# A decoder layer on eight cores: the first modulation's weights in four blocks of feature columns, and the first product taken pair by pair

### Which function is being tuned?

```python
mod = (silu(c) @ w_ada + b_ada).reshape(c.shape[0], 9, 1, D_MODEL)
h = x * (1 + mod[:, 1]) + mod[:, 0]
x = layer_norm(ALPHA * x + 0.5 * mod[:, 2] * swiglu(h, ffn1_wg, ffn1_wu, ffn1_wd), ln_g[0], ln_b[0])
h = x * (1 + mod[:, 4]) + mod[:, 3]
out, k_a, v_a, k_b, v_b = mixer(h)          # windowed attention with a relative bias
x = layer_norm(ALPHA * x + mod[:, 5] * out, ln_g[1], ln_b[1])
h = x * (1 + mod[:, 7]) + mod[:, 6]
x = layer_norm(ALPHA * x + 0.5 * mod[:, 8] * swiglu(h, ffn2_wg, ffn2_wu, ffn2_wd), ln_g[2], ln_b[2])
```

### What does the change do?

The weights of the first modulation come in four blocks. Block i holds, for all eight row tiles, the 256 columns of the shift and the 256 of the scale that belong to the feature tiles 2i and 2i + 1; it goes to a region of its own (two in the ring of the weight pieces, one in ROWS, one over ADAT and CB). Each block is two loads, and right behind it the load of its pair of input tiles; the first two weight pieces come behind the first block, and the load of CB waits for the last block's product. TensorE does a block's product as eight matmuls, two row tiles in each quarter of the partitions, and a matmul against GROUP_SUM adds the four quarters and turns the row at once, where four transposes stood. VectorE makes the modulation and the input tiles of that pair, and TensorE goes on to the first product of the pair before, with the chunks of the bias lines between. Weight piece 1's remainder moves from VectorE to GpSimd.

```diff
--- before.py
+++ after.py
@@ -182,7 +182,7 @@
 RINGS, RAWS = 6, 4
 
 
-BY_DVE = [q in (1, 2) or PIECES[q][0] == "w_q" and PIECES[q][1] in (2, 4, 6) or PIECES[q][0] == "w_k" and PIECES[q][1] < 3 for q in range(len(PIECES))]
+BY_DVE = [q == 2 or PIECES[q][0] == "w_q" and PIECES[q][1] in (2, 4, 6) or PIECES[q][0] == "w_k" and PIECES[q][1] < 3 for q in range(len(PIECES))]
 
 
 LAST_DOWN = PIECE_AT["ffn1_wd", FT - 2]
@@ -253,7 +253,8 @@
         G = [arena.at(f"G{i}", [P, 2, 2, T], F32R, at["G"] + 16 * T * i) for i in range(2)]
 
         HF = [arena.at(f"HF{g}", [P, KT, TG], F32, at["G"] + 16 * T * (1 - g)) for g in range(2)]
-        ADA4 = arena.at("ADA4", [P, KT, 2048], F32, at["H"])
+        ADA4 = [arena.at(f"ADA4_{i}", [P, KT, 512], F32, o) for i, o in enumerate(
+            (at["RING"] + 16 * D, at["RING"] + 32 * D, at["ROWS"], at["ADAT"]))]
         Whi = [arena.at(f"Whi{i}", [P, D], F32R, at["RING"] + 8192 * i) for i in range(RINGS)]
         Wlo = [arena.at(f"Wlo{i}", [P, D], F32R, at["RING"] + 8192 * i + 4096) for i in range(RINGS)]
         Whi += [arena.at(f"WhiL{i}", [P, D], F32R, at["ADAT"] + 8192 * i) for i in range(2)]
@@ -277,6 +278,7 @@
         CB = arena.at("CB", [P, 2, D], F32, at["CB"])
         RSTD = [arena.at(f"RSTD{g}", [P, TG], F32, at["RSTD"] + 4 * TG * g) for g in range(2)]
         modrow = arena.at("modrow", [P, 512], F32, at["RSTD"])
+        GROUP_SUM = arena.at("GROUP_SUM", [P, 32], F32, at["RSTD"] + 2304)
         modT = arena.at("modT", [P, MT, 2], F32, at["modT"])
         vecT = arena.at("vecT", [P, MT + 6 * KT], F32, at["vecT"])
         ident = arena.at("ident", [P, P], F32, at["ident"])
@@ -379,7 +381,7 @@
         c_in, rows_in, rel_in, cb_in = (sem(x) for x in ("c_in", "rows_in", "rel_in", "cb_in"))
         hot_in, x_in = [sem(f"hot_in{i}") for i in range(2)], [sem(f"x_in{i}") for i in range(4)]
         rel_hi, rel_lo, hot_set = sem("rel_hi"), sem("rel_lo"), sem("hot_set")
-        ada4_in = [sem(f"ada4_in{i}") for i in range(KT)]
+        ada4_in = [sem(f"ada4_in{i}") for i in range(4)]
         const_ready, silu_ready, silu_zero = sem("const_ready"), sem("silu_ready"), sem("silu_zero")
         line_mm, line_evac, lines_out, lines_spread = (sem(x) for x in ("line_mm", "line_evac", "lines_out", "lines_spread"))
         ada4_done, ada4_evac, ada4_turned = sem("ada4_done"), sem("ada4_evac"), sem("ada4_turned")
@@ -487,6 +489,8 @@
             act.wait_ge(raw_in[r], 16 * (RAW_USES[r].index(q) + 1))
             if q in (LAST_DOWN, LAST_DOWN + 1):
                 act.wait_ge(ada_used, NADA)
+            if 2 <= q < RINGS:
+                act.wait_ge(ada4_done, q // 2)
             if ring_before(q) is not None:
                 act.wait_ge(*used(ring_before(q)))
             act.activation(Whi[ring_slot(q)][:, :], RAW[r][:, :], ACT.Copy).then_inc(w_hi, 1)
@@ -529,16 +533,43 @@
         def prep_input(dve, n):
 
             a, b = A9[n][:, :, :], B9[n][:, :, :]
-            if n:
-                for i in (3 * n, 3 * n + 1):
-                    prep_step(dve, dve.tensor_tensor(mod(i), mod(i), vec(i * KT), ALU.add))
+            for i in (3 * n, 3 * n + 1):
+                prep_step(dve, dve.tensor_tensor(mod(i), mod(i), vec(i * KT), ALU.add))
             prep_step(dve, dve.tensor_scalar(a, mod(3 * n + 1), 1.0, None, ALU.add))
-            if n == 0:
-                prep_step(dve, dve.tensor_copy(b, mod(0)))
-                return
             prep_step(dve, dve.tensor_tensor(b, a, ln_b(n - 1), ALU.mult))
             prep_step(dve, dve.tensor_tensor(b, b, mod(3 * n), ALU.add))
             prep_step(dve, dve.tensor_tensor(a, a, ln_g(n - 1), ALU.mult))
+
+        def ada_row_dve(dve, i):
+            dve.wait_ge(ada4_done, i + 1)
+            need(dve, ada4_turned, i)
+            dve.tensor_copy(modrow[:, :], bank[7]).then_inc(ada4_evac, 1)
+
+        def ada_pair_dve(dve, i):
+
+            pair = slice(2 * i, 2 * i + 2)
+            both = modT[:, 0:2 * KT, :].rearrange("p (s k) n -> p s k n", s=2)[:, :, pair, :]
+            turned = bank[6][:, 8 * i:8 * i + 8].rearrange("p (s k n) -> p s k n", s=2, k=2)
+            added = vecT[:, 0:2 * KT].rearrange("p (s k) -> p s k", s=2)[:, :, pair].unsqueeze(3).to_broadcast([P, 2, 2, 2])
+            dve.wait_ge(ada4_turned, i + 1)
+            prep_step(dve, dve.tensor_tensor(both, turned, added, ALU.add))
+            dve.tensor_copy(B9[0][:, pair, :], modT[:, pair, :])
+            prep_step(dve, dve.tensor_scalar(A9[0][:, pair, :], modT[:, KT + 2 * i:KT + 2 * i + 2, :], 1.0, None, ALU.add))
+
+        def ada_mm_pe(pe, i):
+
+            pe.wait_ge(ada4_in[i], 32)
+            need(pe, ada4_evac, i)
+            for k in range(KT):
+                last = pe.matmul(bank[7][32 * (k % 4):32 * (k % 4) + 32, :], siluT[:, k, :], ADA4[i][:, k, :], start=(k < 4), stop=(k >= 4))
+            last.then_inc(ada4_done, 1)
+
+        def ada_turn_pe(pe, i):
+
+            pe.wait_ge(ada4_evac, i + 1)
+            for c in range(4):
+                last = pe.matmul(bank[6][:, 8 * i + 2 * c:8 * i + 2 * c + 2], modrow[:, c * P:(c + 1) * P], GROUP_SUM[:, 0:2], start=True, stop=True)
+            last.then_inc(ada4_turned, 1)
 
         def prep_gate(dve, n, factor):
             i = 3 * n + 2
@@ -589,7 +620,7 @@
         def input_pair_act(act, i):
             k = 2 * i + 1
             act.wait_ge(x_in[i], 16)
-            act.wait_ge(h_full, 1)
+            act.wait_ge(h_full, 3 * i + 1)
             act.activation(HF[1][:, k, :], Y[:, k, TG:], ACT.Identity, bias=B9[0][:, k, 0:1], scale=A9[0][:, k, 0:1]).then_inc(h_full_act, 1)
             for n, (k, g) in enumerate(((2 * i, 0), (2 * i, 1), (2 * i + 1, 0))):
                 act.wait_ge(h_full, 3 * i + n + 1)
@@ -663,10 +694,10 @@
         def down_bank(v):
             return bank[4 + (v % 4 if v < 2 * KT * (CH - 1) else v % 3)]
 
-        def first_up_pe(pe):
+        def first_up_pe(pe, i):
 
             (ghi, glo), (uhi, ulo) = weights(pe, "ffn1_wg", 0), weights(pe, "ffn1_wu", 0)
-            for k in range(KT):
+            for k in (2 * i, 2 * i + 1):
                 ks = slice(k * P, (k + 1) * P)
                 for g in range(2):
                     pe.wait_ge(h_lo_dve, h_at(0, g, k))
@@ -1204,11 +1235,12 @@
                       [(a, min(a + 512, WIDE_A + WIDE_B)) for a in range(WIDE_A, WIDE_A + WIDE_B, 512)]
 
 
-        LINES_FIRST = len(line_chunks) - KT + 1
+        LINE_STEPS = [range(0, 5), range(5, 7), range(7, 11), range(11, 13), range(13, 14), range(14, len(line_chunks))]
+        assert len(line_chunks) in (14, 15)
         HOT_PARTS = ((0, line_chunks[4][1]), (line_chunks[4][1], WIDE_A + WIDE_B))
 
         def line_bank(i):
-            return i % 6
+            return i % 6 if i < 12 else 4 + i % 2
 
 
         BOTH = (0, 1)
@@ -1227,16 +1259,20 @@
             for i, (a, b) in enumerate(HOT_PARTS):
                 sp.dma_start(HOT[:, a:b], io["const_hot"][:, a:b]).then_inc(hot_in[i], 16)
             sp.dma_start(cT[:, :, :], io["c_t"]).then_inc(c_in, 16)
-            for k in range(KT):
-                sp.dma_start(ADA4[:, k, :], io["w_ada_first"][:, k, :]).then_inc(ada4_in[k], 16)
             sp.dma_start(vecT[:, :], io["vec_t"]).then_inc(rows_in, 16)
             sp.dma_start(xS[:, :, :], io["xs_t"]).then_inc(rows_in, 16)
-            for q in range(2):
-                fetch(sp, q)
             for i in range(4):
+                for s in range(2):
+                    first = s * D + 2 * P * i
+                    sp.dma_start(ADA4[i][:, :, 2 * P * s:2 * P * (s + 1)],
+                                 io["w_ada_first"][:, :, first:first + 2 * P]).then_inc(ada4_in[i], 16)
+                if i == 0:
+                    for q in range(2):
+                        fetch(sp, q)
                 sp.dma_start(Y[:, 2 * i:2 * i + 2, :], io["x_t"][:, 2 * i:2 * i + 2, :]).then_inc(x_in[i], 16)
             for q in range(2, RAWS):
                 fetch(sp, q)
+            sp.wait_ge(ada4_done, 4)
             sp.dma_start(CB[:, :, :].rearrange("p n k -> p (n k)"), bass.AP(io["c_rows"].tensor, 0, [[0, P], [1, 2 * D]])).then_inc(cb_in, 16)
             for q in range(RAWS, RINGS):
                 fetch(sp, q)
@@ -1524,21 +1560,25 @@
             dve.memset(siluT[:, :, :], 0.0).then_inc(silu_zero, 1)
             dve.wait_ge(rel_hi, 1)
             dve.tensor_tensor(RELlo[:, :], REL[:, :], RELhi[:, :].bitcast(F32), ALU.subtract).then_inc(rel_lo, 1)
-            for i, (a, b) in enumerate(line_chunks):
+            def line_dve(i):
+                a, b = line_chunks[i]
                 dve.wait_ge(line_mm, i + 1)
                 dve.tensor_copy(HOT[0:NH, a:b], bank[line_bank(i)][0:NH, 0:b - a]).then_inc(line_evac, 1)
-            dve.wait_ge(ada4_done, 1)
-            dve.tensor_copy(modrow[:, :], bank[7]).then_inc(ada4_evac, 1)
-            dve.wait_ge(ada4_turned, 1)
+
+            for i in LINE_STEPS[0]:
+                line_dve(i)
```

(47 more changed lines are left out.)

### What did one profiled run look like?

How to read it: one execution, slowest core, us unless ns; L and a number is a source line. 1 busy time by engine, 2 the same in 40 slices (tenths; PEclk the granted TensorE clock), 3 DMA queues, 4 the chain that set the end, 5 groups by cost and what they waited for, 6 DMA issues and landing times.

```text
span 929.6 us, 11910 instructions; the slowest of 8 cores (925.9 to 929.6 us)
## 1 busy us (share of the span) xinstructions
PE 877.6 (94%) x4673; PEld 729.4 (78%) x4673; DVE 563.0 (61%) x955; ACT 217.0 (23%) x358; POOL 282.6 (30%) x159
## 2 busy tenths in 40 slices
PE   4699999999999999999999998979999999999996
PEld 0199989999999999999999887879876664444443
DVE  2488959494949484948523637831123465966685
ACT  3162222212222121212122045452124201010100
POOL 0135644444444444445444017163200002000000
PEclk9789999999999999999999999989999977888887
DMA  8966638484838393627313101757675155555530
GB/s 257 329 205 241 210 112 214 117 219 112 228 104 228 103 230 102 204 68 204 91 46 92 46 1 46 199 107 176 212 258 176 75 198 164 178 177 165 151 113 23
DMA packets 57219, 143.72 MB, mean 155 GB/s; under 512 B 22981, under 2 KB 25845, under 8 KB 55286
## 3 DMA queue, kind: packets, MB, share of 16 engines
q1 hardware_dynamic: 57164, 142.95, 52.6%
HBM read 141.50 MB, written 8.70 MB: 162 GB/s over the span
## 4 chain that ended last, share of the span: by engine, by line
PE 82%; DVE 9%; DMA 3%; ACT 3%; issue 2%; SPq 1%; POOL 0%; ACTq 0%; DVEq 0%
PE psum L507 18%; PE psum L509 17%; PE psum L508 17%; PE psum L1883 10%; PE psum L1908 5%; DMA ADA<-in_w_ada_first 3%; PE psum L902 2%; DVE JUNK L561 2%; PE psum L1868 2%; DVE JUNK L564 1%; PE psum L1815 1%; PE psum L1816 1%; PE psum L1817 1%; PE psum L835 1%; PE psum L870 1%
## 5 line engine op out<-in xcount | busy, mean ns | idle before, releaser
L507 PE MATMUL psum<-H,Whi 128*128 128x352 f32 x800 | 260.9, 326 | 9.0 <-DVE H L586 7.2
L508 PE MATMUL psum<-H,Whi 128*128 128x352 f32 x800 | 259.5, 324 | 0.0
L509 PE MATMUL psum<-H,Wlo 128*128 128x352 f32 x800 | 259.3, 324 | 0.0
L498 POOL TENSOR_TENSOR Wlo<-RAW,Whi 128x1024 fp32r<-128x1024 f32 x74 | 198.9, 2705 | 169.9 <-ACT Whi L492 169.9
L507 PEld LDWEIGHTS psum<-H,Whi 128*128 128x128 f32 x800 | 152.1, 190 | 11.3 <-issue 8.1
L508 PEld LDWEIGHTS psum<-H,Whi 128*128 128x128 f32 x800 | 152.1, 190 | 0.1
L509 PEld LDWEIGHTS psum<-H,Wlo 128*128 128x128 f32 x800 | 152.1, 190 | 0.0
L745 DVE SCALAR_TENSOR_TENSOR Y<-psum,G,Y 128x352 f32<-128x352 f32 x176 | 101.5, 581 | 29.5 <-PE psum L509 29.4
L492 ACT ACTIVATE Whi<-RAW 128x1024 fp32r<-128x1024 f32 x82 | 82.4, 1047 | 140.6 <-PE psum L509 97.9
L729 POOL TENSOR_TENSOR G<-GF,G 128x352 fp32r<-128x352 f32 x44 | 52.9, 1202 | 195.1 <-ACT G L724 195.1
L507 PE MATMUL psum<-G,Whi 128*128 128x352 f32 x320 | 104.6, 327 | 7.4 <-DVE Y L745 7.4
(11 more groups left out here) (255 smaller groups left out, 905.1 us busy)
## 6 DMA issues: line engine op xcount, KB each, us to landing
ADAT<-in_w_ada_t SPq DMA_DIRECT2D x56, 512.0 KB, 5.5
RAW<-in_ffn_wg SPq DMA_DIRECT2D x22, 512.0 KB, 5.0
RAW<-in_ffn_wu SPq DMA_DIRECT2D x22, 512.0 KB, 7.0
RAW<-in_ffn_wd SPq DMA_DIRECT2D x22, 512.0 KB, 5.3
SLOT<-in_ffn_wg SPq DMA_DIRECT2D x22, 512.0 KB, 4.9
SLOT<-in_ffn_wu SPq DMA_DIRECT2D x22, 512.0 KB, 4.9
ADA<-in_w_ada_first SPq DMA_DIRECT2D x8, 1024.0 KB, 20.4
SLOT<-in_ffn_wd SPq DMA_DIRECT2D x16, 512.0 KB, 4.1
```

Source lines behind the costliest of these rows:

```text
L498: eng.tensor_tensor(Wlo[ring_slot(q)][:, :], RAW[raw_slot(q)][:, :], Whi[ring_slot(q)][:, :].bitcast(F32), ALU.subtract).then_inc(split_by ...
L507: pe.matmul(out, whi, xhi, start=first, stop=False)
L508: pe.matmul(out, whi, xlo, start=False, stop=False)
L509: return pe.matmul(out, wlo, xhi, start=False, stop=last)
```

### What were the times without the change?

| | us |
|---|---|
| Time before, median of 2 runs (949.47 to 951.12) | 950.29 |
| The profiled execution's own time | 931.43 |
| Its span (slowest core, 4) | 929.6 |
| Spans of the eight cores | 925.9 to 929.6 |
| TensorE matmul busy | 877.6 (94% of the span) |
| VectorE busy | 563.0 (61%) |
| GpSimd busy | 282.6 (30%) |
| ScalarE busy | 217.0 (23%) |
| DMA, queue 1 | 142.95 MB, 52.6% of 16 engines' span |

### What was predicted before the run?

Loads bound TensorE in the first 48 us, then a serial chain leads to the first product. A gain of 8.5 to 10.5 us at most, less three deductions, left about 5 us of 950.3: 945 us, range 939.5 to 950.5.

### Faster or slower?

The edit cost 0.92% of the run time.

| | before | changed |
|---|---|---|
| median of all timed runs, us | 949.76 (42 runs) | 943.16 (43 runs) |
| changed over before | 1 | 1.0092, 95% interval 1.0061 to 1.0123 |
| span of the profiled execution, slowest core, us | 929.6 | 940.8 |
| first SILU over the eight cores, us | 62.5 to 64.9, median 63.8 | 64.9 to 79.0, median 73.0 |

The change made the kernel slower by 0.92%. The two medians point the other way, since 28 of the 42 runs of the kernel before and 11 of the 43 of the changed one took 948 us or more; the ratio compares only executions in which neither die fell clearly behind the other at a lower granted clock, and it is the measure here.

What follows compares the result with a forecast made beforehand.

Steps and rivals of the forecast that it cites:

- A tenth of 8.4 MB, 2.6 us: Loads of the first modulation's weights: rows of 1 KB instead of 8 KB cost a tenth, 2.6 us, taken off the gain.
- strongest way to the other side: Weight loads at the start: rows of 1 KB run at two thirds of the rate, 13 us more, about 954 us.
- A quarter of the product: First product: after the last loads at about 47 us and two input steps, only a quarter remains, 4 to 7 us.
- They have slack: Early pairs of the first product: they can fall to the slow clock too, but have slack; no size given.
- That gives back 1 to 3 us: SILU waiting for stored bias lines, VectorE waiting for late weights and doing two modulation tiles between units: 1 to 3 us lost.
- The sum of the arrangement: Start up to the first SILU: first product ends at 54 to 56 us instead of 64.6, 8.5 to 10.5 us at most.
- What the start gains or loses stays until the end: After the first product TensorE is busy 9.8 of 10 us, so the start's gain should stay until the end.

### Why was the prediction wrong?

The prediction was 945 us from 950.3, that is 0.56% faster; measured was 0.92% slower. The main cause is the loads of the first modulation's weights. As pieces of 1 KB that lie 8 KB apart in memory they moved 215 to 269 GB/s in the first 48 us where rows of 8 KB moved 290 to 299 GB/s, and the first SILU came 9.2 us later at the median of the cores. Put into the kernel before, with nothing else of the change, such pieces made it slower by a like ratio, 1.0092 (1.0051 to 1.0133); that it agrees to the last digit is chance. Taken out of the changed kernel by a block-wise layout, they gave back 10.6 us of the first SILU. Read at the first SILU, the miss has two parts: the loads cost 10.6 us where 2.6 were taken off, and the arrangement, with loads at the old rate, gave 1.4 us where some 7.5 were forecast (8.5 to 10.5, less 1 to 3). Together that is 14 us, as much as lies between the forecast 5 us faster and the measured 9 us slower.

- **"A tenth of 8.4 MB, 2.6 us", for rows of 1 KB.** This term was mis-sized. In the kernel before, the pieces moved the first SILU by 6.4 us at the median (63.8 to 70.2), in the changed one by 10.6 us (62.4 to 73.0). The tenth, which no row stood behind, priced how short the pieces are and put nothing for where they lie. Shortness cost little: laid one behind another, pieces of 1 KB reached 272 to 278 GB/s, where rows of 8 KB reached 293 to 296, and the first SILU came 0.8 us later. What costs is their distance, 8 KB, which the diff shows as column slices of rows of 2048 float32. With 9 KB in its place (and 72 KB between partitions in place of 64) the first SILU came at 65.2 us at the median, 7.8 us earlier than in the changed kernel's first trace and 6.3 us earlier than in its second. The Trainium skill, "DMA: Bandwidth & Descriptors", section "Latency and other measured facts", reports lower rates for rows at large powers of two apart, from 512 KiB up, and full rate again with a padding of 4 KiB. The distance there is that from one partition's row to the next. These runs agree in kind, with 8 KB between pieces and 64 KB between partitions, and a padding of 1 KB to each piece's row. The prediction had named slow rows as its strongest way to the other side, at two thirds of the rate and 954 us, and gave them too little weight.
- **"A quarter of the product" behind the last load.** Wrong. TensorE's program has the last block's product and turn ahead of the third pair, so two pairs, half of the product, stand behind the last block. With rows of 8 KB that was, on the earliest core, 46.1 us for the block, 3.8 us for its product and turn, 7.7 us for two pairs at the full clock: 57.6, where I forecast 54 to 56.
- **"They have slack", of the early pairs at the slow clock.** Wrong. With rows of 8 KB, TensorE waited 3 to 4 us for the second block and its granted clock fell to 0.50. On three cores it stayed there until after 40 us, and the matmuls of the first pair started 0.29 us apart in place of 0.16. Their last block's product began at 49.9 to 50.8 us, where it began at 46.1 to 47.3 on three cores whose clock rose sooner, and their first SILU came at 63.2 to 64.0 us in place of 59.0 to 60.3.
- **"That gives back 1 to 3 us", for the SILU and for later loads.** The size was right, the engine was not. It was ScalarE, not VectorE, that came late: it stands in order behind CB and the weight pieces that are now loaded late. TensorE idled 3.56 us behind the first product on the slowest core, and 2.60 us with rows of 8 KB, where it idled 0.25 to 0.88 us in the kernel before.
- **The sum of the arrangement, 8.5 to 10.5 us at most, less what is taken off.** With loads at the old rate the first SILU was only 1.4 us earlier than before. From the second block's product at about 29 us on, TensorE did modulation products, turns, pairs and bias lines in one row, and reached the last block as it landed on the earliest core, and later on others. So with full-speed loads the forecast gain was still not there.
- **What the start gains or loses stays until the end.** Right: 13.5 us at the first SILU and 13.8 us at the end on core 3.

### What carries over to other kernels?

When a load is cut another way, look at the source's address pattern, not at its bytes and its number of pieces alone: short pieces at an even distance of 8 KB moved 210 to 269 GB/s in this case, the same pieces in sequence 272 to 278, and rows of 8 KB 293 to 296. If the host lays the tensor out, lay it out in the order of the loads. And a pipeline over blocks is worth only what stands behind its last block: read that from the order of each engine's program, for every engine, since a late load in front of the next step holds that step too. Work between the blocks has slack only if it is priced at the clock that the waits leave it.

### What did the runs show of the hardware?

With pieces 8 KB apart the cores lost unequally: in the second trace of the changed kernel, on another chip, the even cores moved 250 to 257 GB/s and the odd ones 210 to 225 GB/s, with the same loads. In its first trace only cores 4 and 6 stood out (269 and 263 GB/s, the others 215 to 231). Pieces in sequence made all alike (272 to 278). Why some cores are favoured was not tried.

TensorE's granted clock has stretches of 0.81 besides its two levels of 1.2 and 2.4 GHz (0.50 and 1.00), and pairs of cores take it together. Changed kernel, the token feed-forward, 784 to 910 us, core 0 and below it core 3:

```profile
784.00:910.00 126.00, 122.34 (x341) 55.77 (x340) 107.95 (x173) 12.11 (x32) 1.44 (x1) 1.00 0.55 167
```

```profile
784.00:910.00 126.00, 126.00 (x279) 53.69 (x278) 90.63 (x144) 11.69 (x30) 1.39 (x1) 0.81 0.56 164
```

All eight cores of the kernel before were at 0.81 in this stretch of their profiled execution. In the changed one cores 0, 1, 4 and 5 were not (0.97 to 1.00), and ended at 904.5 to 916.7 us, though core 0 had the latest start of all. The Trainium skill, "TensorE: Matmul & The Clock Gate", section "Seeing it yourself", tells of a limiter that takes a whole die to 13/16 of the clock when three of its cores run dense matmuls. The level agrees (0.81); here it held two cores of a die and not the other two. Whether cores that start apart from one another escape it more often, which would explain the lower median of the changed kernel, was only argued and stays open. The kernel before with pieces of 1 KB speaks against it: its cores start 6.8 us apart too, and its median was 958.49 us (7 runs) beside 950.39 on that chip.
